# One layer of a hybrid diffusion backbone: spatial products inside the weight quarters, gathers and first expert's split during routing, four tiles mixed on TensorE at the end

**Profiler page.** How to read it: one execution, slowest core, us unless ns; L and a number is a source line. 1 busy time by engine, 2 the same in 40 slices (tenths; PEclk the granted TensorE clock), 3 DMA queues, 4 the chain that set the end, 5 groups by cost and what they waited for, 6 DMA issues and landing times. The chain is left out here.

```text
span 1692.6 us, 25566 instructions
## 1 busy us (share of the span) xinstructions
PE 1441.1 (85%) x9113; PEld 1187.0 (70%) x9113; DVE 1058.2 (63%) x1513; ACT 735.5 (43%) x1266; POOL 581.3 (34%) x844
## 2 busy tenths in 40 slices
PE   4799998987855999999999997799936999999953
PEld 2588887976645889999999986355535877777741
DVE  2678885251554656666666654576456988888736
ACT  4511112231443555554555431222204888787733
POOL 0331121220045776655766400221002444434310
PEclk8899999998766999999999999899956999999986
DMA  9633221102333323223232211711052999999826
GB/s 361 218 112 112 87 63 40 64 26 71 132 91 84 73 60 75 77 69 81 63 77 65 55 42 48 273 63 63 38 239 80 357 375 367 362 351 348 340 79 271
DMA packets 211343, 247.68 MB, mean 146 GB/s; under 512 B 79156, under 2 KB 174232, under 8 KB 198424
## 3 DMA queue, kind: packets, MB, share of 16 engines
q1 hardware_dynamic: 200080, 224.48, 39.2%
q0 software_dynamic: 9664, 17.32, 2.8%
q10 hardware_dynamic: 1480, 4.31, 0.6%
HBM read 212.33 MB, written 51.55 MB: 156 GB/s over the span
## 5 line engine op out<-in xcount | busy, mean ns | idle before, releaser
L639 DVE SCALAR_TENSOR_TENSOR kvr<-zp,convw,kvr 128x1024 f32 (+1 forms) x96 | 142.9, 1489 | 12.2 <-DVE kvr L639 0.3
L544 PE MATMUL psZ<-hl,wh 128*128 128x512 f32 (+1 forms) x376 | 127.8, 340 | 0.0
L1846 PE MATMUL ps6Y<-wo,oT 128*128 128x512 f32 x256 | 114.9, 608 | 3.4 <-issue 2.3
L2328 PE MATMUL ps8G<-whi,hgTh 128*128 128x512 f32 x264 | 108.1, 409 | 0.9 <-DVE wgul L2434 0.9
L2329 PE MATMUL ps8G<-wgul,hgTh 128*128 128x512 f32 x264 | 105.2, 399 | 0.0
L2330 PE MATMUL ps8G<-whi,hgTl 128*128 128x512 f32 x264 | 105.2, 398 | 0.0
L2434 DVE TENSOR_TENSOR wgul<-wgu,whi 128x2048 fp32r<-128x2048 f32 x33 | 75.6, 2292 | 44.1 <-ACT whi L2381 44.1
L1421 DVE COPY_PREDICATED xl<-cst,ps5T 128x256 f32<-128x256 uint32 x120 | 52.9, 440 | 69.2 <-PE ps5T L1221 69.2
L1846 PEld LDWEIGHTS ps6Y<-wo,oT 128*128 128x128 f32 x256 | 49.2, 195 | 63.4 <-issue 62.0
L1221 PE MATMUL ps5T<-inv,lc 128*128 128x128 f32 x480 | 79.3, 289 | 15.8 <-DVE inv L1474 13.0
L2287 POOL COPY is<-idxs 128x1 uint32<-128x1 uint32 x33 | 44.0, 1334 | 137.0 <-ACT yo L2401 137.0
(11 more groups left out here) (389 smaller groups left out, 4329.7 us busy)
## 6 DMA issues: line engine op xcount, KB each, us to landing
wgu<-in_w_gate SPq DMA_DIRECT2D x33, 1024.0 KB, 7.4
wgu<-in_w_up SPq DMA_DIRECT2D x33, 1024.0 KB, 16.0
wd<-in_w_down SPq DMA_DIRECT2D x33, 1024.0 KB, 16.9
wm<-in_w_mod SPq DMA_DIRECT2D x7, 2048.0 KB, 17.9
scratch_low<-lTe SPq DMA_DIRECT2D x40, 256.0 KB, 2.3
lTa<-scratch_low SPq DMA_DIRECT2D x40, 256.0 KB, 2.9
yp<-scratch_ypair SPq DMA_DIRECT2D x16, 512.0 KB, 10.0
wr<-in_w_in SPq DMA_DIRECT2D x15, 512.0 KB, 4.1
```

What stands on the lines that cost most here:

```text
L544: pe.matmul(psZ[b][:, q, at:at + n], wh[b][:, k, :], lo, start=False, stop=False)
L639: ins = dve.scalar_tensor_tensor(out=og, in0=src, scalar=w, in1=og, op0=ALU.mult, op1=ALU.add)
L1846: last = pe.matmul(psY[:, n, :], oT[t % 2][:, k, :], wo[:, k, n * 512:(n + 1) * 512], start=(k == 0), stop=(k == KT - 1))
L2328: pe.matmul(psG[h][:, :, :], hgTh[h][:, k, :], whi[h][:, :, k, :], start=(k == 0), stop=False)
```

**Timings so far.**

| what | value |
|---|---|
| median of 3 runs | 1693.03 us (1690.61 to 1696.93) |
| the profiled execution's own time | 1694.4 us, its span 1692.6 us |
| TensorE busy | 1441.1 us (85%) |
| VectorE, ScalarE, GpSimd busy | 1058.2, 735.5, 581.3 us |
| gated stage, first to last product of a quarter | 294.8 to 413.0 us |
| granted clock of TensorE 285-295, 321-345, 345-353, 378-388 us | 0.75, 1.00, 0.69, 0.71 |
| routing and first gathers, about 1238 to 1285 us | VectorE 29.7 us busy, granted clock 0.50 |
| first products of expert 0, 1285 to 1300 us | granted clock 0.50, transfers busy 0.26 |
| experts, 1320 to 1400 us | TensorE 78.9 of 80 us busy, clock 1.00, transfers busy 0.96 |
| last stage | from 1645.9 us to the end |

**Reference program.**

```python
def chunk_gmlp(u, v, ln_g, ln_b, w_s, b_s):          # 8 chunks of 128 tokens, 8 groups of 64 channels
    uh = gelu(u); v32 = gelu(v)
    vn = layer_norm_per_group(v32) * ln_g + ln_b
    s = einsum("gpq,bcqgd->bcpgd", w_s, vn) + b_s.T[:, :, None]
    return uh * s

def hier_moe(h, p):                                  # top-1 of 4 groups, then top-2 of 8 experts in it
    ...
    for e in range(N_EXPERTS):                       # 32 experts
        hid = silu(h2 @ p["w_gate"][e]) * (h2 @ p["w_up"][e])
        y = y + combine[:, e:e + 1] * (hid @ p["w_down"][e])

z = h @ w_in                                         # its columns U and VA feed chunk_gmlp
...
x = x + gate2 * rms_norm(hier_moe(h, p), g_post2)
```

**Patch.** In the gated stage the split of quarter 0 moves into the block before (`wal0`, `s_w0h`), and `spatial(0)` and `spatial(1)` move from between the quarters to behind the third tile of quarters 2 and 3, with ScalarE's `gated` likewise. In routing GpSimd makes the low part of expert 0's gate and up weights, ScalarE the high part, GpSimd issues the gathers of experts 0 and 1 as soon as the list is written, and TensorE does 20 further transposes. In the last stage four tiles (1, 3, 5, 7) instead of three (2, 4, 6) are mixed on TensorE, each in a PSUM tile of its own, and VectorE no longer waits for the sum of squares before it multiplies a tile that it mixed itself.

```diff
@@ block c2, gated quarter 0
                         sp.dma_start(wa0[:, :, :], win[:, :, OFF_U + AW:OFF_U + AW + 256]).then_inc(s_w0, 16)
-                        sp.wait_ge(s_w0, 16)
 gpsimd:
                         low(7, 0, False)
+                        gp.wait_ge(s_w0h, 1)
+                        gp.tensor_tensor(wal0[:, H:, :], wa0[:, H:, :], hl[:, H:, 0:CTX].bitcast(F32), ALU.subtract)
 scalar:
+                            if f == 1:
+                                act.wait_ge(s_w0, 16)
+                                act.activation(hl[:, :, 0:CTX], wa0[:, :, :], ACT.Copy).then_inc(s_w0h, 1)
 vector:
+                        dve.wait_ge(s_w0h, 1)
+                        dve.tensor_tensor(wal0[:, 0:H, :], wa0[:, 0:H, :], hl[:, 0:H, 0:CTX].bitcast(F32), ALU.subtract)
@@ block c3, gated stage, tensor
                         for n in range(4):
-                            pe.wait_ge(s_lw, n + 1)
-                            if n == 0:
-                                pe.wait_ge(s_l0, 1)
+                            if n:
+                                pe.wait_ge(s_lw, n)
                             for t in range(TL):
                                 m = n * TL + t
+                                if n >= 2 and t == 3:
+                                    if n == 2:
+                                        pe.wait_ge(s_wse, 1)
+                                    spatial(n - 2)
...
-                            if n == 1:
-                                pe.wait_ge(s_wse, 1)
-                                spatial(0)
-                            if n == 2:
-                                spatial(1)
@@ scalar
-                        high(0)
                         for n in range(4):
                             for t in range(TL):
                                 m = n * TL + t
+                                if n >= 2 and t == 3:
+                                    gated(n - 2)
...
-                            if n in (1, 2):
-                                gated(n - 1)
@@ block c7, routing, gpsimd
                 for b in range(2):
-                    gp.memset(hg[b][:, :], 0.0)
+                    last = gp.memset(hg[b][:, :], 0.0)
+                last.then_inc(s_hz, 1)
+                gp.wait_ge(s_wh7, 1)
+                gp.tensor_tensor(wgul[0][:, :, HT:, :], wgu[0][:, :, HT:, :], whi[0][:, :, HT:, :].bitcast(F32), ALU.subtract)
+                gp.tensor_tensor(wgul[0][:, :, 0:HT, :], wgu[0][:, :, 0:HT, :], whi[0][:, :, 0:HT, :].bitcast(F32), ALU.subtract)
+                gp.wait_ge(s_hz, 1)
+                gp.wait_ge(s_ix, 1)
+                for e in range(2):
+                    gp.tensor_copy(ig[e][:, :], idxg[:, e:e + 1]).then_inc(s_ig, 1)
+                for e in range(2):
+                    gp.wait_ge(s_ig, 2)
+                    gp.sem_inc(s_g7, 1)
+                    gp.indirect_dma_start(out=hg[e][:, :], out_offset=None, in_=scratch["h2"][:, :],
+                                          in_offset=bass.IndirectOffsetOnAxis(ap=ig[e][:, 0:1], axis=0),
+                                          bounds_check=SEQ - 1, oob_is_err=False).then_inc(s_hg[e], 16)
@@ scalar
+                act.wait_ge(s_w[0], 32)
+                act.activation(whi[0][:, :, :, :], wgu[0][:, :, :, :], ACT.Copy).then_inc(s_wh7, 1)
@@ tensor
+                for n in range(20):
+                    pe.transpose(psX7[:, (n % 4) * P:(n % 4 + 1) * P], ident, ident)
@@ vector
-                ch.link(dve.tensor_copy(idxg[:, :], tok[:, :]))
+                dve.tensor_copy(idxg[:, :], tok[:, :]).then_inc(s_ix, 1)
@@ block c8, experts: the split and the first two gathers are gone
-                for e in range(3):
-                    gather(e)
+                gather(2)
...
-                high(0)
...
-                low(0)
@@ block c10, last stage
-            psZ = [pb(c10, f"psZ10{i}", [P, 2, 512]) for i in range(3)]
-            ON_PE = (2, 4, 6)
+            psZ = [pb(c10, f"psZ10{i}", [P, 2, 512]) for i in range(4)]
+            ON_PE = (1, 3, 5, 7)
...
-                    if i >= 3:
-                        pe.wait_ge(s_zg, ON_PE[i - 3] + 1)
...
                 def gained(t):
-                    dve.wait_ge(s_sq, t + 1)
+                    if t in slot:
+                        dve.wait_ge(s_sq, t + 1)
+                    else:
+                        wait_mixed(dve, t)
                     dve.tensor_tensor(zg[t % 2][:, :], mixed(t), g2row[:, :], ALU.mult).then_inc(s_zg, 1)
```

More of the change, by code:

```diff
@@ L428, in program @@
                     NPIECE = 10
+                    wal0 = nc.alloc_sbuf_tensor_at("wal0", [P, KT, 256], F32R, offset=wa0_at)
                     wq = [wa0, nc.alloc_sbuf_tensor_at("wq1", [P, KT, 256], F32, offset=lw_at)]
@@ L434, in program @@
                     s_pw, s_mr, s_pq, s_wz = (sem(c2, n) for n in ("s_pw", "s_mr2", "s_pq", "s_wz"))
-                    s_w0 = sem(c2, "s_w0")
+                    s_w0, s_w0h = (sem(c2, n) for n in ("s_w0", "s_w0h"))
                     hv = nc.alloc_sbuf_tensor_at("hv", [P, KT // 2, NTOK], F32R, offset=vt_at)
@@ L661, in program @@
                     wa = [wa0, sb(c3, "wa1", [P, KT, 256])]
-                    wal = [nc.alloc_sbuf_tensor_at(f"wal{i}", [P, KT, 256], F32R, offset=o) for i, o in enumerate((wa0_at, wa1_at))]
+                    wal = [wal0, nc.alloc_sbuf_tensor_at("wal1", [P, KT, 256], F32R, offset=wa1_at)]
                     wah = [hl[:, :, 0:CTX],
@@ L674, in program @@
                     psG = [pb(c3, f"psG{i}", [P, TL, HD]) for i in range(2)]
-                    s_ws, s_ln, s_wst, s_wse, s_pa, s_gelu, s_var, s_std, s_vn, s_sp, s_oe, s_og, s_ov, s_dve, s_st, s_hw, s_lw, s_l0, s_oo = (
+                    s_ws, s_ln, s_wst, s_wse, s_pa, s_gelu, s_var, s_std, s_vn, s_sp, s_oe, s_og, s_ov, s_dve, s_st, s_hw, s_lw, s_oo = (
                         sem(c3, n) for n in ("s_ws", "s_ln", "s_wst", "s_wse", "s_pa", "s_gelu", "s_var", "s_std",
-                                             "s_vn", "s_sp", "s_oe", "s_og", "s_ov", "s_ach", "s_st", "s_hw", "s_lw3", "s_l0", "s_oo"))
+                                             "s_vn", "s_sp", "s_oe", "s_og", "s_ov", "s_ach", "s_st", "s_hw", "s_lw3", "s_oo"))
                     s_wa = [sem(c3, f"s_wa{i}") for i in range(2)]
@@ L704, in low @@
                         def low(n):
-                            lo = H if n == 0 else 0
-                            gp.wait_ge(s_hw, n + 1)
-                            gp.tensor_tensor(wal[n % 2][:, lo:, :], wa[n % 2][:, lo:, :], wah[n % 2][:, lo:, :].bitcast(F32),
+                            gp.wait_ge(s_hw, n)
+                            gp.tensor_tensor(wal[n % 2][:, :, :], wa[n % 2][:, :, :], wah[n % 2][:, :, :].bitcast(F32),
                                              ALU.subtract).then_inc(s_lw, 1)
-                        low(0)
                         low(1)
@@ L761, in high @@
                         def high(n):
-                            if n == 0:
-                                act.activation(wah[0][:, :, :], wa[0][:, :, :], ACT.Copy).then_inc(s_hw, 1)
-                                return
                             if n == 1:
@@ L813, in _ @@
                         ch = Chain(dve, s_dve)
-                        dve.wait_ge(s_hw, 1)
-                        dve.tensor_tensor(wal[0][:, 0:H, :], wa[0][:, 0:H, :], wah[0][:, 0:H, :].bitcast(F32),
-                                          ALU.subtract).then_inc(s_l0, 1)
                         dve.wait_ge(s_ln, 32)
@@ L2034, in program @@
               nc.alloc_sbuf_tensor_at("hg1", [P, D], F32, offset=vt_at + 4 * KT * P * 4)]
+        whi = [sb(moe, f"whi{i}", [P, 2, KT, DE], F32R) for i in range(2)]
+        ig = [sb(moe, f"ig{i}", [P, 1], U32) for i in range(2)]
+        s_hg = [sem(moe, f"s8_hg{i}") for i in range(2)]
         s_w = [sem(moe, f"s8_w{i}") for i in range(R)]
@@ L2075, in program @@
             ovid = t7("ovid", [1, NOVER + 1])
+            psX7 = pb(c7, "ps7X", [P, 512])
             psR = pb(c7, "ps7R", [P, TL, NE])
@@ L2080, in program @@
                 sem(c7, "s7_" + n) for n in ("k7", "ch", "ex", "exd", "oh", "rk", "ab", "pp", "su"))
+            s_hz, s_wh7, s_ix, s_ig, s_g7 = (sem(c7, "s7_" + n) for n in ("hz", "wh", "ix", "ig", "g7"))
             block = c7.enter_context(nc.Block())
@@ L2231, in program @@
         with moe, ExitStack() as c8:
-            whi = [sb(c8, f"whi{i}", [P, 2, KT, DE], F32R) for i in range(2)]
             wdh = [sb(c8, f"wdh{i}", [P, 2, D], F32R) for i in range(2)]
@@ L2243, in program @@
             yo = [sb(c8, f"yo{i}", [P, D]) for i in range(2)]
-            ig, is_ = ([sb(c8, f"{n}{i}", [P, 1], U32) for i in range(2)] for n in ("ig", "is"))
+            is_ = [sb(c8, f"is{i}", [P, 1], U32) for i in range(2)]
             psT = pb(c8, "ps8T", [P, KT, P])
@@ L2252, in program @@
             NW = NE + 1
-            s_hg = [sem(c8, f"s8_hg{i}") for i in range(2)]
```

(19 more changed lines are left out.)

**Predicted.** The three changed places were taken as serial, so time saved in each reaches the end. Gated stage 16 to 17, routing and first expert 6.5, last stage 4: 27 us, 1693 - 27 = 1666 us, between 1657 and 1677.

**Outcome.** Change in run time: -1.1%.

The changed kernel takes 1675.02 us (median of 4 runs, 1671.04 to 1681.07), the kernel before 1692.02 us (4 runs, 1690.61 to 1696.93). The ratio is 0.9887, with a 95% interval from 0.9865 to 0.9909. The profiled executions have spans of 1675.5 and 1692.6 us, 17.1 us apart.

The account below looks back on a forecast made before the run.

Parts of the forecast that it names:

- all three terms: Gated stage 16 to 17 us, routing and first expert 6.5 us, last stage 4 us; sum 27 us.
- its term: Gated stage: first quarter begins earlier, 5.3 us; two waits go, 9.5 us; faster clock, about 2 us; sum 16 to 17.
- The mis-sized term: Gated stage: shorter pauses keep TensorE's clock up, about 2 us, estimated from a clock of 0.69 to 0.75 around them.
- Two steps failed: Routing: early gathers and expert 0's weights split during routing bring the first product from 1294.5 to 1289, 5 us.
- over 20 us of slack: Routing: GpSimd's two splits of expert 0's weights have over 20 us of slack.
- its way to the other side: GpSimd's splits slow VectorE's routing chain by half its 30 busy us, spatial products delay evictions: 1705 us; slower 0.02.
- The faster clock forecast from the 20 transposes: Routing and first expert: a faster clock after the added transposes brings 1 to 2 us more.
- the 6 us at most: Last stage: 1.28 us of idle, four times, goes, and one mix of 1.28 us goes to TensorE.
- the missed point: Last stage: transfers and a slow TensorE at the start keep some of at most 6 us, leaving 4 us.

**Why the time fell in the range though all three terms were off.**

**The main cause.** The gain comes from the gated stage. With that part alone on the kernel before, the kernel took 1675.6 us, ratio 0.9876 (0.9859 to 0.9892); the whole change has 0.9887 (0.9865 to 0.9909). With the routing part alone it took 1696.7 us beside 1695.5, ratio 1.0015 (0.9998 to 1.0031).

The prediction had 27 us, 1666 us, between 1657 and 1677; 17.0 us and 1675.0 us were measured. That this lies inside the range, 2 us from its slow end, is in part luck: the gated stage brought 4 us more than its term, routing 7 less and the last stage 2 less, and stretches that nothing touches took 5 us more. Had the clock in the gated stage given only what its term allowed, the kernel would have taken nearly 1680 us.

**The gated stage was forecast at 16 to 17 us; the traces show 20.8.** The steps were right. The first quarter's split moved into the block before was to let TensorE begin at 289.4 us and not at 294.8: it begins at 289.1, 5.8 us earlier. The spatial products inside the quarters were to end two waits of 9.5 us: they are gone, and one of 1.1 us is new, where the second half of the first group waits for ScalarE, which had a weight split of 1.90 us to do before it could empty the first PSUM tile. That leaves 8.4 us. The mis-sized term was the clock, put at 2 us; it gave 6.6. The first two rows are of the trace before, the others of the trace after:

```profile
348.87 6.68 PE L729 MATMUL psG<-vn,ws 128*128 128x512 f32 x8 [4.45 <-DVE vn L844]
383.60 6.40 PE L729 MATMUL psG<-vn,ws 128*128 128x512 f32 x8 [5.02 <-DVE vn L844]
```

```profile
346.21 1.88 PE L734 MATMUL psG<-vn,ws 128*128 128x512 f32 x4
349.22 1.98 PE L734 MATMUL psG<-vn,ws 128*128 128x512 f32 x4 [1.13 <-ACT vn L783]
374.08 3.79 PE L734 MATMUL psG<-vn,ws 128*128 128x512 f32 x8
```

Before, the two groups of spatial products came behind pauses of 4.5 and 5.0 us and took 6.7 and 6.4 us at a granted clock of 0.51 and 0.57, nearly 1.2 GHz. Inside the quarters they run at 1.00 (2.4 GHz). Tiles of a quarter follow each other at 2.88 us; the eviction of the tile behind a group comes 7.7 and 6.5 us behind the one ahead of it, so the groups cost 4.8 us, of which 1.1 are the new wait, and 3.6 us. Without the waits both groups take 7.3 us and not 13.1: 5.7 us less. The other 0.9 us lie in the first tile of quarter 0, evicted 4.6 us behind its first product, before 5.5. The sum is 5.8 + 8.4 + 5.7 + 0.9 = 20.8 us. The two parts of this change, the early split and the moved products, were not run apart; their shares are read from the traces.

**Routing and first expert were forecast at 6.5 us; they gave nothing.** Two steps failed. The two rows of the trace before that they are measured against (from the start of routing at 1239.39 us the second stands at 47.8 us):

```profile
1256.81 0.69 DVE L2175 TENSOR_TENSOR r_tmp<-r_ohk,r_rank 128x512 f32<-128x512 f32 x1
...
1287.20 1.97 PE L2315 MATMUL ps8T<-cst,hg 128*128 128x128 f32 x8 [10.60 <-DMA hg<-scratch_h,ig]
```

The first was that GpSimd's split of expert 0's weights, two subtractions, has over 20 us of slack and so costs nothing. It has the slack (it ended at 1242.55 us, the list came at 1263.51), but it takes VectorE's time: the product of the one-hot rows with the ranks took 0.69 us before and 3.64 us after. It was issued at 1239.45 us, beside a GpSimd subtraction that ran from 1238.05 to 1242.55, and ended 0.54 us behind it; two copies from PSUM just ahead took 0.42 and 0.18 us, as before. The first of the two subtractions, from 1233.59 us on, ran while VectorE waited for TensorE and cost nothing. The list of tokens was written 2.9 us later. In three further kernels with these two subtractions the product took 3.94 to 4.15 us and again ended 0.54 or 0.55 us behind the second one. With the split taken out of routing that product took 0.69 us again and the list came at 38.4 us, as before. Cut into eight pieces, the split held the product for 0.16 us only, and then three small instructions behind it, 2.4 us in all. The prediction had named a slowed routing chain as its way to the other side, and then given it no share in the sum. The Trainium skill's page "SBUF — State Buffer", in "Who interferes with whom", states that a VectorE instruction with two inputs in SBUF and a GpSimd instruction that reads SBUF shut each other out for the whole instruction, and that `tensor_scalar` can be in the way too; by that rule the long product waits, the PSUM copies do not, and the trace agrees in both. The small instructions held beside the eight pieces, 0.40 to 1.19 us in place of 0.17 or 0.18, were two `tensor_scalar` and one with two SBUF inputs.

The second was that a gather issued earlier gives a product that starts earlier. The gathers of experts 0 and 1 are now issued ahead of the end of the routing block, and the block does not end until both have landed. Marks behind explicit waits put the landings 3.6 and 4.5 us behind the gathers' starts, TensorE began 1.1 us behind the second mark, and the waits themselves cost only 0.2 to 0.5 us. Before, the next block started about 1 us behind VectorE's last instruction and TensorE waited for the first gather alone, 3.5 us. With the gathers early and the split left where it was, the first gather started 3.6 us earlier than in the kernel before, and TensorE's transposes at 47.7 us against 47.8: the early start was given back to the last byte of the second gather. Which of the steps at the end of a block holds it was not taken apart, and a single early gather was not tried.

The split itself had little to win: before, the first product waited 0.92 us for it. The faster clock forecast from the 20 transposes did not come either. They end near 1266.1 us, TensorE then stands idle for 6.5 us, and the transposes of expert 0 run at a granted clock of 0.50 as before. Behind the first product things went somewhat faster: 7.7 us to the release of expert 3's load, before 8.6. But that goes with the early split and not with the 20 transposes: in the five traces with the early split it is 6.6 to 7.7 us, in the three without it 8.0 to 8.6, and the kernel with the split put back and the transposes kept is among those, at 8.1. From the start of routing, expert 3's load is released at 64.2 us, before at 63.7.

**The last stage was forecast at 4 us; the trace shows 1.9.** It was not run alone, but its length is steady: 46.7 to 46.8 us in the three traces with the old one, 44.7 to 45.1 in the four with the new one. That VectorE no longer waits for the sum of squares of its own tiles was right: from the first to the last sum into x it takes 22.9 us, before 26.4. But these 3.5 us are what is left of the 6 us at most that the prediction counted for the waits and the mix that goes to TensorE: two waits of 0.9 us stay before tiles that TensorE mixed, and what was saved ahead of the first sum into x was lost again. That start is the missed point: it was to lose 2 of the 6 us, and it did not only keep all that lay in it but cost 1.7 us more than before. Tile 1 is now TensorE's, the first of its products behind a long pause: 8 matmuls in 6.5 us at a clock of 0.56, and VectorE stands idle for 6.67 us with tile 0 still to be finished behind the wait. The first sum into x comes 17.1 us into the stage, before 15.4. With tile 0 finished first the stage took 43.1 us, not 44.8.

**The rest is spread.** The stretch between the gated stage and routing, which nothing touches, took 819.9 us in the trace of the kernel before and 820.8 to 824.9 us in the others, also in the one with the gated stage unchanged (824.5). Of the 3.5 us between the traces before and after 2.9 lie in the last 11 us of the scan, where the granted clock fell in one and not in the other. The experts behind the release of expert 3's load took 342.9 and 344.4 us, and 341.3 to 345.5 over eight traces. By the traces the sum reads 20.8 - 0.6 + 1.9 = 22.1 us for the changed parts, less 3.5 and 1.5 us in the scan and expert stretches: the 17.1 us between the spans.

**What to carry to other kernels.**

GpSimd work that is free on its own engine is not free while VectorE runs the chain that sets the end: put it where VectorE waits or works from PSUM, and do not expect shorter pieces to help if the chain consists of many small SBUF instructions. A transfer started ahead of a block's end gains nothing if the block waits for its landing; count from the last landing. Products that would stand alone between two pauses are cheaper inside a busy stretch, first for the pause, and then for the clock.

**What was not expected of the hardware.**

The granted clock can fall in one run and not in another where TensorE did the same. Near the end of the scan the trace after has 0.51 in 7 us in which TensorE was busy for 6.47, and the same products at the same place ran at 1.00 in the trace before. In the 4 us ahead of this place TensorE was busy for 2.63 us in both traces, at 1.00 (the first two rows are of the trace after, the third of the trace before; columns: window, us, busy time and count of TensorE, its weight loads, VectorE, ScalarE and GpSimd, granted clock, share of the transfers, GB/s):

```profile
1019.00:1023.00 4.00, 2.63 (x20) 2.38 (x20) 0.42 (x1) 0.38 (x1) 0.00 (x0) 1.00 0.14 37
1023.00:1030.00 7.00, 6.47 (x28) 5.99 (x28) 0.42 (x1) 0.00 (x0) 0.00 (x0) 0.51 0.00 0
```

```profile
1044.00:1047.00 3.00, 2.48 (x22) 2.29 (x22) 0.42 (x1) 0.00 (x0) 0.00 (x0) 1.00 0.00 0
```

```profile
1024.32 0.63 PE L1336 MATMUL ps5S<-un,bkt 128*128 128x128 f32 x2
```

The last row, of the timeline after, is one pair of products, 0.63 us; before it took 0.39 us. That fall cost 2.9 us and decided more between the two traces than the whole part on routing. It does not need the change in the gated stage: five of the eight traces show it, among them one with that stage as before, and they have 823.4 to 824.9 us for the untouched stretch; the three without it have 819.9 to 822.8. What decides whether it comes is open.
